# Moving the causal mask, the state decay and a gating product of a chunked scan from GpSimd to VectorE, and the loop edge of TensorE by one tile

## The chip, the cores and the metric

The program runs on one core of a Trainium2 chip. The metric is the device time of one execution in microseconds (us). A core has TensorE (PE, with its weight loads as PEld), VectorE (DVE), ScalarE (ACT), GpSimd (POOL) and SyncE (SP, which here only issues transfers). Each has its own instruction stream; they meet through semaphores.

## The reference

One layer of a hybrid model over 1152 tokens (128 context tokens and 1024 latent ones), model width 1024, all float32:

```
h    = adaLN(rmsnorm(x))
proj = h @ w_in                        # one wide projection
xbc  = silu(depthwise_conv5(xbc))      # inputs of the SSD mixer
cs   = cumsum(dt * a)                  # per chunk of 128 tokens, 32 heads, 2 directions
decay[i,j] = exp(cs[i] - cs[j]) where i >= j, else 0
y_diag = (C @ B^T * decay) @ (dt * x)  # inside a chunk
state_c = exp(cs_end) * state_{c-1} + contrib_c
y      = y_diag + exp(cs) * (C @ state) + d * x      # forward scan + backward scan
y      = rmsnorm(y * silu(z)) @ w_ssd_out
o      = hgrn2(q, f, i)                # a second recurrent mixer, 8 heads, 2 directions
x     += gate * ((g1 * y + g2 * o) @ w_out)
x     += gate * swiglu_ffn(adaLN(rmsnorm(x)))
```

Outputs are the tokens after a last norm and the final states of both mixers for the context.

## The kernel before

Four stages follow each other: `setup` (modulation vectors, normalised input), `mixers` (projection and both scans), `merge_and_ffn`, `last_norm`. The change lies in `mixers`.

`mixers` works on eight groups. A group is four SSD heads (two tiles of 128 channels) and one HGRN head. TensorE projects one weight tile against three token blocks of 384 columns; one such unit is 24 matmuls (three products of split float32 operands times eight slices of the contraction) and writes one of two PSUM banks. Stage A of a group has 18 slots: in slot k TensorE runs unit k (`project`) and then its part of the SSD scan (`ssd(g, k)`). Stage B has 18 more slots with the units that make the next group's SSD inputs, and the HGRN scan. Each of the other engines runs its own part of slot k in the order of its own stream: its `ssd(g, k)`, then the evacuation of unit k (`a_evac`), then in some slots a conversion of the next weight tile (`high` on ScalarE, `low` on VectorE, the latter in slots 1, 4, 7, 10, 13 and 16).

The SSD scan has nine chunks of 128 tokens. For chunk c, with the slot in which each engine does it:

- SyncE loads `cumb[:, c % 3]`, the cumulated log decay of 4 heads and 2 directions along the free axis, the same on all 128 partitions (`load_cum`, line 606; three buffers). The loads of chunks 4, 5 and 6 stand in its queue behind a weight load that waits for VectorE's `low` of slot 7, those of chunks 7 and 8 behind one that waits for the `low` of slot 10.
- GpSimd, slot c + 4: two `affine_select` put -1e30 where the mask forbids (line 1649).
- ScalarE, slot c + 5: eight exponentials with a bias per partition (line 1038).
- VectorE, slot c + 5: adds the two directions (line 1354) and multiplies by C B^T out of PSUM (line 1358) into `mm`.
- TensorE, slot c + 6: products with `mm`, and with the forward and backward states (lines 758 to 772). It first waits for `y_made` of chunk c - 1, since the banks are shared.
- VectorE, slot c + 7: puts the parts together (lines 1330, 1333, 1338), updates the forward state `s_f` (line 1336, after GpSimd has scaled it, line 1646) and counts `y_made`.
- TensorE, slot c + 7: transposes the sum (line 781). VectorE, slot c + 8: adds d * x (line 1344). GpSimd, slot c + 8: multiplies by the gate `z_t` (line 1655).

Nothing is reordered at run time; each stream is in order. Groups 0 to 6 run in a hardware loop (`Fori`) on every engine. The loop is cut in the middle of stage A: its body begins at slot 9 of a group (`EDGE`), goes through stage B and ends with slots 0 to 8 of the next group, so that its back edge is jumped six times, in the middle of the SSD scans of groups 1 to 6. Groups 0 and 7 have no jump there. On TensorE the cut is one unit later than on the others: `early_a` projects unit 9 ahead of the edge, and `late_a` begins with `ssd(g, 9)`.

## Time and profile before

| | |
|---|---|
| median of 3 runs | 3353.09 us (3352.7 to 3355.25) |
| the profiled execution, its own time | 3353.09 us |
| its span | 3351.3 us |
| TensorE busy | 3222.5 us (96%) |
| VectorE busy | 1613.6 us (48%) |
| ScalarE busy | 1246.0 us (37%) |
| GpSimd busy | 693.1 us (21%) |

The span is that of the instructions in the trace; the execution's own time has 1.8 us more around it. A kernel whose TensorE is busy all the time can hide anything the other engines do, as long as what TensorE waits for is there when it comes to it; so what counts is when things are ready and not how busy an engine is on average.

### The profile page before, as it was taken

Reading aid. Unit: us, or ns where it says so; the run is one execution under the profiler, and the core shown is the slowest. Engines: PE = TensorE matmul, PEld = TensorE weight load, DVE = VectorE, ACT = ScalarE, POOL = GpSimd, SP = SyncE. Lnnn points to the kernel's source line nnn. Section 1 sums busy time; section 2 is a strip of 40 time slices with the busy share of each in tenths; the row PEclk is TensorE's granted clock in tenths of the full one; section 3 lists DMA queues with packets and bytes.
Section 4 is the critical chain, followed back from the end, with each engine's and each line's share of the span. In section 5 each row is a group of like instructions: output and inputs, shape, how many; then the busy total and the mean of one; then the engine's idle time right before and its main releaser. Section 6 shows DMA issues by size and latency. Waiting matters only on the chain. (4 is left out here: it accounts for less than half of the span.)

```text
span 3351.3 us, 53945 instructions
## 1 busy us (share of the span) xinstructions
PE 3222.5 (96%) x18968; PEld 3081.5 (92%) x18968; DVE 1613.6 (48%) x2786; ACT 1246.0 (37%) x2334; POOL 693.1 (21%) x887
## 2 busy tenths in 40 slices
PE   7879999999999999999999998999989999999997
PEld 2379999999999999999999997999979999999997
DVE  1474666746757568466674533344343222232233
ACT  4434545445355453554545533212242201210213
POOL 0003424514344234342451430000210000000000
PEclk9989999999999999999999998999989999999998
DMA  8411212222122122221221224442311111111112
GB/s 310 138 54 53 88 44 71 73 60 90 37 74 75 44 73 71 61 89 44 71 73 56 84 67 152 136 131 82 91 47 45 39 38 50 38 44 44 38 36 77
DMA packets 295784, 250.53 MB, mean 75 GB/s; under 512 B 11432, under 2 KB 268432, under 8 KB 295568
## 3 DMA queue, kind: packets, MB, share of 16 engines
q1 hardware_dynamic: 250752, 197.43, 18.9%
q10 hardware_dynamic: 44816, 50.35, 4.8%
q8 instruction: 120, 1.97, 0.2%
q14 instruction: 96, 0.79, 0.1%
HBM read 211.26 MB, written 36.47 MB: 74 GB/s over the span
## 5 line engine op out<-in xcount | busy, mean ns | idle before, releaser
L706 PE MATMUL bank<-h_hi,w_hi 128*128 128x384 f32 (+1 forms) x2520 | 877.5, 348 | 32.6 <-DVE z_t L1298 16.7
L706 PE MATMUL bank<-h_hi,w_lo 128*128 128x384 f32 (+1 forms) x2520 | 847.0, 336 | 0.0
L706 PE MATMUL bank<-h_lo,w_hi 128*128 128x384 f32 (+1 forms) x2520 | 846.4, 336 | 0.0
L1855 PE MATMUL bank<-a_hi,v_hi 128*128 128x384 f32 x1440 | 491.1, 341 | 31.4 <-DVE a_lo L2066 11.5
L706 PEld LDWEIGHTS bank<-h_hi,w_hi 128*128 128x128 f32 (+1 forms) x2520 | 474.4, 188 | 39.6 <-DVE z_t L1298 17.0
L1855 PE MATMUL bank<-a_lo,v_hi 128*128 128x384 f32 x1440 | 486.1, 338 | 0.0
L1855 PE MATMUL bank<-a_hi,v_lo 128*128 128x384 f32 x1440 | 485.7, 337 | 0.0
L706 PEld LDWEIGHTS bank<-h_lo,w_hi 128*128 128x128 f32 (+1 forms) x2520 | 474.7, 188 | 3.7
L706 PEld LDWEIGHTS bank<-h_hi,w_lo 128*128 128x128 f32 (+1 forms) x2520 | 473.6, 188 | 1.2
L1679 POOL TENSOR_TENSOR kq<-kq,fg 128x384 f32<-128x384 f32 x288 | 282.7, 1012 | 274.4 <-PE bank L823 273.0
L1855 PEld LDWEIGHTS bank<-a_hi,v_hi 128*128 128x128 f32 x1440 | 273.5, 190 | 44.9 <-issue 34.4
L1855 PE MATMUL bank<-b_hi,v_hi 128*128 128x384 f32 x912 | 304.7, 334 | 0.4 <-DVE v_lo L1956 0.4
L1855 PE MATMUL bank<-b_hi,v_lo 128*128 128x384 f32 x912 | 304.6, 334 | 0.0
L1855 PE MATMUL bank<-b_lo,v_hi 128*128 128x384 f32 x912 | 304.6, 334 | 0.0
L1292 DVE SCALAR_TENSOR_TENSOR acc<-bank,taps,acc 128x372 f32<-128x372 f32 (+5 forms) x512 | 249.4, 508 | 89.6 <-ACT acc L950 79.2
L1855 PEld LDWEIGHTS bank<-a_lo,v_hi 128*128 128x128 f32 x1440 | 274.5, 191 | 0.0
L1855 PEld LDWEIGHTS bank<-a_hi,v_lo 128*128 128x128 f32 x1440 | 274.2, 190 | 0.0
L1878 ACT ACTIVATE v_hi<-raw 128x1024 fp32r<-128x1024 f32 x99 | 104.8, 1059 | 300.3 <-PE bank L1855 294.2
L1038 ACT ACTIVATE cumb<-cumb,tok_g 128x128 f32<-128x128 f32 x576 | 176.0, 389 | 78.3 <-POOL cumb L1649 57.4
L2011 DVE TENSOR_TENSOR small<-small,bank 128x384 f32<-128x384 f32 x66 | 36.6, 554 | 296.3 <-PE bank L1855 296.3
L1855 PEld LDWEIGHTS bank<-b_hi,v_hi 128*128 128x128 f32 x912 | 171.2, 188 | 0.7 <-issue 0.7
L1855 PEld LDWEIGHTS bank<-b_lo,v_hi 128*128 128x128 f32 x912 | 171.2, 188 | 0.0
(250 smaller groups left out, 4432.4 us busy)
## 6 DMA issues: line engine op xcount, KB each, us to landing
raw<-in_w_in SPq DMA_DIRECT2D x104, 512.0 KB, 3.8
cumb<-cum_scratch SPq DMA_DIRECT2D x72, 512.0 KB, 5.6
raw<-in_ffn_w SPq DMA_DIRECT2D x60, 512.0 KB, 3.7
ada<-in_ada_w SPq DMA_DIRECT2D x12, 2048.0 KB, 9.4
small<-gate_scratch ACTq DMA_DIRECT2D x72, 192.0 KB, 2.4
gate_scratch<-th ACTq DMA_DIRECT2D x48, 192.0 KB, 1.9
y_scratch<-x_t SPq DMA_DIRECT2D x8, 1152.0 KB, 4.4
small<-y_scratch ACTq DMA_DIRECT2D x48, 192.0 KB, 2.4
```

The source lines that it names most:

```text
L706: last = pe.matmul(out, w[i][:, k, 0:cols_n], h[:, k, blk(hb)], start=(k == 0 and j == 0), stop=(k == KT - 1 and j == 2))
L1038: last = act.activation(e, e, ACT.Exp, bias=tok_g[:, 0, c, r:r + 1])
L1292: ins = dve.scalar_tensor_tensor(out, src, taps[:, ti, j:j + 1], out, ALU.mult, ALU.add)
L1679: ins = pool.tensor_tensor(v, v, w.broadcast_to([P, 2, n, s]), ALU.mult)
L1855: last = pe.matmul(banks[3 * s + b][:, 0:BW], wp[s][:, k, :], operand[ap][:, k, blk(b)], start=(k == 0 and j == 0), stop=(k == kt - 1 and ...
L1878: act.activation(w_hi[s][:, :, :], raw[s][:, :, :], ACT.Copy).then_inc(w_high, 1)
L2011: dve.tensor_tensor(tmp[b][:, :], gate[b][:, :], bank, ALU.mult).then_inc(freed, 1)
```

## The change

1. The mask. The two `affine_select` of GpSimd are gone. VectorE instead takes the minimum of the loaded 128x1024 tile and a value per partition and head (at the end of its `ssd(g, k)`, for chunk k - 4). After the exponentials, in place of the addition of the two directions, it writes by two predicated copies of 128x512: one side of the diagonal from the backward half, and the diagonal from `dts_g`, the sum of both directions' dt. The product with C B^T stays.
2. The decay of the forward state `s_f` (128x256) and the product with the gate `z_t` (128x256) move from GpSimd to VectorE. TensorE's transposes now wait for that product (`yt_made`), not for the update before it.
3. TensorE's cut moves from behind unit 9 to behind `ssd(g, 8)`: the loop body now begins with `project(9)`. The order of its matmuls is the same.
4. Once, before the groups: a third small transfer (128 KB) that ScalarE and VectorE wait for, a conversion of it to the mask type (128x256), nine small matmuls (64 rows, 32 columns) and one evacuation (128x288) to make `dts`. Per group, GpSimd gathers `dts_g` (128x36).

The core of the diff:

```
@@ sync: once
+            sp.dma_start(acc[0][:, 0:2 * P], m["sides_in"].rearrange("p d i -> p (d i)")).then_inc(cols_in, 16)
@@ tensor, ssd(g, k)
                     if c > 0:
-                        pe.wait_ge(x_upd.sem, x_upd.at(g, c))
+                        pe.wait_ge(yt_made.sem, yt_made.at(g, c))
@@ tensor: once
+            for c in range(NC):
+                pe.matmul(S[4][:, c * 32:(c + 1) * 32], dt_c[0:64, chunk(c)], cst[0:64, K_FOLD:K_FOLD + 32],
+                          start=True, stop=True)
@@ tensor: the cut
-            def early_a(g):
-                for k in range(EDGE):
-                    project(g, k // NB, k % NB, k % NB)
-                    ssd(g, k)
-                project(g, EDGE // NB, EDGE % NB, EDGE % NB)
-
-            def late_a(g):
-                for k in range(EDGE, SLOTS):
-                    if k > EDGE:
-                        project(g, k // NB, k % NB, k % NB)
+            def stage_a(g, slots):
+                for k in slots:
+                    project(g, k // NB, k % NB, k % NB)
                     ssd(g, k)
...
-            early_a(0)
+            early, late = range(0, EDGE), range(EDGE, SLOTS)
+            stage_a(0, early)
             with pe.Fori(0, G - 1) as g:
-                late_a(g)
+                stage_a(g, late)
...
-                early_a(g + 1)
+                stage_a(g + 1, early)
@@ scalar
-                    wait(side_ready, g, c + 1)
+                    wait(cap_ready, g, c + 1)
...
-            act.wait_ge(cols_in, 32)
+            act.wait_ge(cols_in, 48)
...
+            act.activation(dts[:, :, :].rearrange("p c r -> p (c r)"), S[4][:, 0:288], ACT.Copy)
@@ vector, ssd(g, k)
                         wait(yt_ready, g, c)
+                        if c < NC - 1:
+                            ch.add(dve.tensor_tensor(heads(s_f[:, :]), heads(s_f[:, :]),
+                                                     per_head(dec_g[:, c, 0:HPG]), ALU.mult))
...
-                            wait(sf_scaled, g, c)
...
-                        ins = dve.scalar_tensor_tensor(x_t[:, e, chunk(c)], x_t[:, e, chunk(c)],
...
-                    ins.then_inc(x_upd.sem, 1)
+                        ch.add(dve.scalar_tensor_tensor(x_t[:, e, chunk(c)], x_t[:, e, chunk(c)],
...
+                    ch.wait(dve)
+                    dve.tensor_tensor(x_t[:, :, chunk(c)], x_t[:, :, chunk(c)], z_t[:, :, chunk(c)],
+                                      ALU.mult).then_inc(yt_made.sem, 1)
...
-                    ch.add(dve.tensor_tensor(v[:, 0:512], v[:, 0:512], v[:, 512:1024], ALU.add))
+                    dve.sem_inc(merge_clear, 1)
+                    ch.add(dve.copy_predicated(v[:, 0], side[0], v[:, 1]))
+                    ch.wait(dve)
+                    dve.sem_inc(merge_clear, 1)
+                    ch.add(dve.copy_predicated(v[:, 0], side[1], both))
                     ch.wait(dve)
...
+                if 4 <= k < 4 + NC:
+                    c = k - 4
+                    dve.wait_ge(cum_in[c % 3], g * 48 + 16 * (c // 3 + 1))
+                    v = cumb[:, c % 3, :].rearrange("p (r i) -> p r i", i=P)
+                    cap = tok_g[:, 3, c, :].rearrange("p (r a) -> p r a", a=1).broadcast_to([P, 8, P])
+                    dve.tensor_tensor(v, v, cap, ALU.min).then_inc(cap_ready.sem, 1)
@@ vector: once
+            dve.wait_ge(cols_in, 48)
+            dve.tensor_copy(sides[:, :, :].rearrange("p d i -> p (d i)"), acc[0][:, 0:2 * P]).then_inc(sides_ok, 1)
@@ gpsimd, ssd(g, k)
-                    scaled(s_f[:, :], s_f[:, :], dec_g[:, c, 0:HPG]).then_inc(sf_scaled.sem, 1)
...
-                        ins = pool.affine_select(v, v, [[0, HPG], [sign, P]], ALU.is_ge, far, base=0,
-                                                 channel_multiplier=-sign)
-                    ins.then_inc(side_ready.sem, 1)
...
-                    pool.tensor_tensor(x_t[:, :, chunk(c)], x_t[:, :, chunk(c)], z_t[:, :, chunk(c)],
-                                       ALU.mult).then_inc(yt_made.sem, 1)
```

## Rows read from the trace of the kernel before

**Rows 1.** The page, part 1: busy time of each engine.

```profile
PE 3222.5 (96%) x18968; PEld 3081.5 (92%) x18968; DVE 1613.6 (48%) x2786; ACT 1246.0 (37%) x2334; POOL 693.1 (21%) x887
```

**Rows 2.** Windows: slots 3 to 12 of group 1, and around one pause of TensorE.

```profile
core 0: us, PE busy (x) PEld busy (x) DVE busy (x) ACT busy (x) POOL busy (x), PEclk, DMA share, GB/s
506.30:564.80 58.50, 57.98 (x356) 56.04 (x355) 36.38 (x68) 30.25 (x86) 26.75 (x40) 1.00 0.27 86
263.80:266.20 2.40, 0.00 (x0) 0.00 (x0) 0.00 (x0) 2.38 (x6) 0.00 (x0) 1.00 0.00 0
266.50:269.80 3.30, 3.30 (x12) 3.30 (x12) 0.00 (x0) 0.00 (x0) 1.52 (x11) 0.50 0.00 0
```

**Rows 3.** Timeline of TensorE, group 1 (slots 8, 9, 12) and group 7 (8, 12).

```profile
start us, us, engine line op out<-in xcount [idle before <-releaser]
534.29 1.00 PE L758 MATMUL bank<-xb,mm 128*128 128x64 f32 x8
...
541.53 0.48 PE L746 MATMUL bank<-c_t,b_t 128*128 128x128 f32 x2 [0.48 <-issue]
542.06 1.10 PE L758 MATMUL bank<-xb,mm 128*128 128x64 f32 x8
...
562.58 1.00 PE L758 MATMUL bank<-xb,mm 128*128 128x64 f32 x8
...
1842.29 1.00 PE L758 MATMUL bank<-xb,mm 128*128 128x64 f32 x8
...
1869.55 1.00 PE L758 MATMUL bank<-xb,mm 128*128 128x64 f32 x8
```

**Rows 4.** Timeline of VectorE, group 1, slots 5 to 10, and one later edge.

```profile
516.81 0.69 DVE L1354 TENSOR_TENSOR cumb<-cumb 128x512 f32<-128x512 f32 x1 [2.56 <-ACT cumb L1038]
...
522.42 0.69 DVE L1354 TENSOR_TENSOR cumb<-cumb 128x512 f32<-128x512 f32 x1 [3.14 <-ACT cumb L1038]
...
528.45 1.22 DVE L1260 TENSOR_TENSOR w_lo<-raw,w_hi 128x1024 fp32r<-128x1024 f32 x1
...
534.80 0.55 DVE L1380 SCALAR_TENSOR_TENSOR q_t<-th,bank 128x384 f32<-128x384 f32 x1 [0.85 <-ACT th L985]
540.07 0.69 DVE L1330 TENSOR_TENSOR t_off<-bank,tok_g 128x512 f32<-128x512 f32 x1 [4.72 <-issue]
...
541.92 0.60 DVE L1344 SCALAR_TENSOR_TENSOR x_t<-x_t,vec_g,bank 128x128 f32<-128x128 f32 x2
542.44 0.69 DVE L1354 TENSOR_TENSOR cumb<-cumb 128x512 f32<-128x512 f32 x1
...
543.76 0.55 DVE L1380 SCALAR_TENSOR_TENSOR s_t<-th,bank 128x384 f32<-128x384 f32 x1
...
549.93 1.22 DVE L1260 TENSOR_TENSOR w_lo<-raw,w_hi 128x1024 fp32r<-128x1024 f32 x1
...
1410.97 0.69 DVE L1330 TENSOR_TENSOR t_off<-bank,tok_g 128x512 f32<-128x512 f32 x1 [3.74 <-issue]
```

**Rows 5.** Timeline of ScalarE, group 1, slots 4 and 5.

```profile
512.17 0.47 ACT L1029 ACTIVATE xb<-bank 128x384 f32<-128x384 f32 x1
514.32 2.45 ACT L1038 ACTIVATE cumb<-cumb,tok_g 128x128 f32<-128x128 f32 x8 [1.68 <-POOL cumb L1649]
```

**Rows 6.** Timeline of GpSimd, group 1: the masks of chunks 4 and 7.

```profile
536.06 1.22 POOL L1649 TENSOR_SCALAR_AFFINE_SELECT cumb<-cumb 128x512 f32<-128x512 f32 x2 [4.96 <-DMA cumb<-cum_scratch]
...
557.25 1.22 POOL L1649 TENSOR_SCALAR_AFFINE_SELECT cumb<-cumb 128x512 f32<-128x512 f32 x2 [4.67 <-DMA cumb<-cum_scratch]
```

**Rows 7.** The loop's branch on TensorE (line 901) and VectorE (1545), min/median/max in ns.

```profile
L901 PEldq COMPARE_BRANCH  x7: 83/3427/3769, 537.9 to 1845.9; - x7
L1545 DVEq COMPARE_BRANCH  x7: 55/63/63, 534.9 to 1842.9; - x7
```

**Rows 8.** Durations of single instructions by tile, min/median/max in ns.

```profile
L1438 DVE COPY_PREDICATED at<-masks,bank x168: 568/589/620, 389.2 to 1970.0; 128x384 f32<-128x384 uint8 x168
L1313 DVE TENSOR_TENSOR kq<-kq,dec_g x56: 424/686/849, 283.9 to 1826.1; 128x256 f32<-128x256 f32 x56
```

**Rows 9.** Timelines ahead of the groups: ScalarE's start of `mixers`, TensorE's transposes of dt.

```profile
148.13 0.63 ACT L1151 ACTIVATE w_hi<-raw 128x512 fp32r<-128x512 f32 x1 [15.16 <-DMA cols<-in_ssd_a_log]
...
260.82 0.77 PE L878 MATMUL bank<-cst,q_t 64*128 64x64 f32 x9
...
265.72 0.46 ACT L1188 ACTIVATE dec<-bank 128x288 f32<-128x288 f32 x1
```

More of the change, by code:

```diff
@@ L51 @@
 TURN_SLOT, SUM_SLOT, O_SLOT = 12, 13, 15
-ACT_ROUND, DVE_ROUND, DT_ACT, DT_DVE = 10, 109, 6, 16
+ACT_ROUND, DVE_ROUND, DT_ACT, DT_DVE = 10, 143, 6, 16
 def level(i):
@@ L130, with build @@
 K_ID, K_ONE = 0, 128
-K_EPS, K_EPS4, K_1, K_W = 256, 257, 258, 260
-def build(nc, cst_in, masks_in, x_prompt, x_sample, c_in, state_ssm, state_hgrn, c_ctx, norm_mix_w, norm_ffn_w,
+K_FOLD, K_EPS, K_EPS4, K_1, K_W = 256, 288, 289, 290, 292
+def build(nc, cst_in, sides_in, masks_in, x_prompt, x_sample, c_in, state_ssm, state_hgrn, c_ctx, norm_mix_w, norm_ffn_w,
           ada_w, ada_b, w_in, ssd_conv_w, ssd_conv_b, ssd_dt_bias, ssd_a_log, ssd_d, ssd_norm_w, hgrn_norm_w,
@@ L471, in mixers @@
     dec_g = sb("dec_g", [P, NC, 8], F32, scope)
+    dts = sb("dts", [P, NC, 32], F32, scope)
+    dts_g = sb("dts_g", [P, NC, HPG], F32, scope)
     taps = sb("taps", [P, 4, TAPS + 1], F32, scope)
     vec_g = sb("vec_g", [P, 5], F32, scope)
+    sides = sb("sides", [P, 2, P], U8, scope)
     cols = sb("cols", [64, 4], F32, scope)
@@ L513, in mixers @@
     bank_free = [sem("bank_free0"), sem("bank_free1")]
-    cols_in, reset_ok = sem("cols_in"), sem("reset_ok")
+    cols_in, sides_ok, reset_ok = sem("cols_in"), sem("sides_ok"), sem("reset_ok")
     taps_ok = sem("taps_ok")
@@ L907, in _ @@
                     hgrn(g, k)
-                early_a(g + 1)
+                stage_a(g + 1, early)
             g = G - 1
-            late_a(g)
+            stage_a(g, late)
             for k in range(8 * NB):
@@ L1352, in ssd @@
                         wait(y_ready, g, c - 1)
-                    v = cumb[:, c % 3, :]
-                    ch.add(dve.tensor_tensor(v[:, 0:512], v[:, 0:512], v[:, 512:1024], ALU.add))
+                    v = cumb[:, c % 3, :].rearrange("p (d h i) -> p d h i", d=2, i=P)
+                    side = [sides[:, a:a + 1, :].broadcast_to([P, HPG, P]) for a in range(2)]
+                    both = dts_g[:, c, :].rearrange("p (h a) -> p h a", a=1).broadcast_to([P, HPG, P])
+                    dve.sem_inc(merge_clear, 1)
[3 more added lines that the diff above has]
+                    ch.add(dve.copy_predicated(v[:, 0], side[1], both))
                     ch.wait(dve)
@@ L1583, in some @@
                 return v[(slice(None),) * (len(v.shape) - 1) + (cut,)]
-            far = pool.to_reg(-1e30)
             def gather_taps(g):
@@ L1609, in gather_group @@
                 pool.tensor_copy(vec_g[:, 2:4], some(vec[:, V_SSDN:V_SSDN + 16], g * 2, 2))
+                pool.tensor_copy(dts_g[:, :, :], some(dts[:, :, :], g * 4, 4))
                 pool.tensor_copy(vec_g[:, 4:5], some(vec[:, V_HGRN:V_HGRN + 8], g, 1)).then_inc(grp_ready, 1)
@@ L1629, in ssd @@
                     ins.then_inc(xp_ready.sem, 1)
-                if 8 <= k < 6 + NC:
-                    c = k - 7
-                    wait(y_ready, g, c + 1)
-                    scaled(s_f[:, :], s_f[:, :], dec_g[:, c, 0:HPG]).then_inc(sf_scaled.sem, 1)
                 if 5 <= k < 5 + NC:
@@ L1642, in ssd @@
                     scaled(xp[:, c % 2, :], xb[:, c, 0:GW], tok_g[:, 1, c, 0:4]).then_inc(xp_ready.sem, 1)
-                if 4 <= k < 4 + NC:
-                    c = k - 4
-                    pool.wait_ge(cum_in[c % 3], g * 48 + 16 * (c // 3 + 1))
-                    pool.sem_inc(side_clear, 1)
-                    for d, sign in ((0, 1), (1, -1)):
-                        v = cumb[:, c % 3, d * 512:(d + 1) * 512].rearrange("p (h i) -> p h i", i=P)
-                        ins = pool.affine_select(v, v, [[0, HPG], [sign, P]], ALU.is_ge, far, base=0,
-                                                 channel_multiplier=-sign)
-                    ins.then_inc(side_ready.sem, 1)
-                if 8 <= k < 8 + NC:
-                    c = k - 8
-                    wait(x_upd, g, c + 1)
-                    pool.tensor_tensor(x_t[:, :, chunk(c)], x_t[:, :, chunk(c)], z_t[:, :, chunk(c)],
-                                       ALU.mult).then_inc(yt_made.sem, 1)
             def hgrn(g, k):
@@ L2169, in constants @@
         masks[:, lv] = (apart >= 1 << lv) & (apart < 2 << lv)
+    sides = np.zeros((P, 2, P), np.float32)
+    sides[:, 0] = i[None, :] < i[:, None]
+    sides[:, 1] = i[None, :] == i[:, None]
+    cst[:, K_FOLD:K_FOLD + 32] = i[:, None] % 32 == np.arange(32)[None, :]
     cst[:, K_EPS], cst[:, K_EPS4], cst[:, K_1] = EPS, 4 * EPS, 1
-    return cst, masks
+    return cst, sides, masks
 def kernel(**inputs):
@@ L2179 @@
     nc = bacc.Bacc("TRN2", target_bir_lowering=False, num_devices=1, dynamic_dma_scratch_size=1024)
-    arrays = dict(zip(("constants", "chunk_masks"), constants(np)))
+    arrays = dict(zip(("constants", "causal_masks", "chunk_masks"), constants(np)))
     for name in _INS:
```

10 lines of the change are left out of this document (4 added, 6 removed).

## The prediction

> **What bounds the kernel now.** I read the page's busy table first: TensorE is busy for 96% of the span, VectorE for 48%, GpSimd for 21% [rows 1]. Then the chain of waits and the waits of TensorE by releaser; both say only that TensorE hardly waits inside the mixers. So I took the first half of stage A of group 1, the stretch that the change touches, by windows: of 58.50 us TensorE is busy 57.98, VectorE 36.38, GpSimd 26.75, at the full clock [rows 2]. TensorE sets the time, and VectorE has 22 us to spare there on average. The average does not decide; the latest moment at which VectorE may deliver does. That moment is read from two timelines. TensorE begins the products of slots 8, 9 and 12 at 534.29, 542.06 and 562.58, and in group 7, which has no jump, slots 8 to 12 take 1869.55 - 1842.29 = 27.26 us, so 6.8 us a slot [rows 3]. Each of these starts waits for `y_made` of the slot, the first thing that VectorE does in it.
>
> Two things on VectorE stand out. At the loop's edge it stops: the evacuation of slot 8 starts at 534.80, and the next instruction at 540.07, 5.27 us later, put down to "issue"; the shortest such gap of the six is 3.74 + 0.56 = 4.30 us [rows 4]. The branch record itself is 0.06 us on VectorE; on TensorE it is 3.43 us (median) [rows 7], of which 0.48 us shows as a pause of the matmuls [rows 3], because the sequencer reaches the branch while queued matmuls still run. Second, GpSimd, not VectorE, sits out the late loads of the decays: chunk 4 arrives at 536.06 after 4.96 us of idling, chunk 7 at 557.25 after 4.67 us [rows 6]. Both loads hang on VectorE's `low`: the one of slot 7 ends at 528.45 + 1.22 = 529.67, 6.39 us before chunk 4 is there, the one of slot 10 at 551.15, 6.10 us before chunk 7 is [rows 4, 6].
>
> **What the change costs, part by part.** All steps in us. Back to back, VectorE's next instruction begins about 0.09 before the end shown, and 0.03 after it where it needs the result.
>
> *Removed from VectorE:* the addition of the two directions, 0.72 from start to start (of 1.32 for addition and product, 542.44 to 543.76, so the product is 0.60) [rows 4].
>
> *Added to VectorE in each slot:* (a) the minimum over 128x1024: `low` has that shape, 1.22 alone [rows 4], 1.13 in a row. (b) Two predicated copies of 128x512. The nearest row is the 128x384 one of line 1438, 0.589 [rows 8]; scaled by columns as an upper bound it is 0.785, and the addition with the same 512 columns, 0.69, is the lower bound [rows 4]. I take 0.71, and with the wait on each and the semaphore step ahead of each 0.84, so 1.68 for both. (c) The state decay, 128x256: 0.42 undisturbed [rows 8], 0.33 in a row. (d) The gate product, 128x256, the same 0.33, and 0.12 for the new wait ahead of it.
>
> A slot of VectorE without `low` is now 3.69 (540.07 to 543.76 [rows 4]) - 0.72 + 1.13 + 1.68 + 0.33 + 0.45 + 0.47 (evacuation) = 7.03, against TensorE's 6.8; with `low` it is 8.16. The slots with everything in them are 8 to 12. So VectorE does not merely lose slack, it becomes the slower engine for five slots. Its `y_made` comes 1.85 + 0.08 (rest of the last part) + 0.33 + 0.04 = 2.3 after its slot begins.
>
> *Slots 5 to 7, by hand.* The minimum of chunk 0 fits in slot 4, and ScalarE is free at 512.6 [rows 5]; its eight exponentials take 2.45 [rows 5], to 515.05. Product and copies 1.68 + 0.60 = 2.28, to 517.35; minimum of chunk 1, to 518.5; exponentials, to 521.0; 2.28, to 523.3; minimum, to 524.45; exponentials, to 527.0; 2.28, to 529.3; minimum, to 530.5; evacuation and `low`, to 532.2. That is 2.5 later than now. It is less than the added work of three slots, 3 x (2.28 + 1.13 - 1.32) = 6.3, because VectorE idled 2.56 and 3.14 there for the exponentials [rows 4]. Nothing on TensorE is late yet: `y_made` of slot 8 comes at 532.2 + 2.3 = 534.5, against 534.29.
>
> *Slot 8 and the edge.* SyncE's loads move with `low`: chunk 4 arrives at 532.2 + 6.39 = 538.6. VectorE now waits for it itself, and what is queued behind that wait is the evacuation of slot 8, the jump, and `y_made` of slot 9. The jump can begin once the minimum is sent off; the gap from there is 4.2 to 5.2 [rows 4], 4.7 taken. VectorE begins slot 9 at 538.7 + 4.7 = 543.4. TensorE's own jump is late too: it now comes straight after `ssd(8)`, whose last wait (`yt_made`) is satisfied about 1.1 after `y_made`, at 535.5. With 3.4 for the branch [rows 7] unit 9 starts at 539.1 rather than at 536.6, and ends at 543.3. That 2.4 is hidden behind VectorE's `y_made` of slot 9 at 543.4 + 2.3 = 545.7, against 542.06 now.
>
> *Slots 9 to 12.* From 543.4: slot 9 7.03, slot 10 8.16. In slot 11 the minimum of chunk 7 waits for its load, 6.10 after the `low` of slot 10, then 1.13 + 0.47: 7.7. Slot 12 begins at 566.3 and `y_made` comes at 568.6. TensorE begins that product at 562.58 now [rows 3]: **6.0 us lost per group with an edge**, six groups, 36.0.
>
> *Groups 0 and 7* have no jump: slot 9 begins at 538.6 + 1.13 + 0.47 = 540.2, `y_made` of slot 12 comes 25.2 later at 565.4, and TensorE without a jump would be there at 534.29 + 27.26 = 561.55 [rows 3]: **3.9 us each**, 7.8. From slot 13 on the minimum is gone and VectorE is just in time: slot 12's rest is 4.4 and the next `y_made` comes at 575.3, TensorE's product at 568.6 + 6.6.
>
> *Once.* The third small transfer delays ScalarE's start [rows 9] by one issue, 0.6 to 1; nine matmuls like those of line 878 take 0.6 and the evacuation of 128x288 0.3 to 0.46 [rows 9], both on the path, since TensorE waits for them. Together 1.5 to 3, 2.2 taken.
>
> *At nothing:* GpSimd's gather of `dts_g` lies in its idle time of slots 0 and 1, 0.2 us if uncovered. What GpSimd no longer does gives nothing back, as TensorE never waited for it by more than fractions of a us.
>
> **The sum:** 36.0 + 7.8 + 2.2 = 46.0 on the span of 3351.3, so 3397.3, and 1.8 around it: **3399 us**. The profiled execution's own time, 3353.09, is the median of the runs.
>
> **A rule weighed against the rows.** Line 1313 takes 0.42 alone and up to 0.85 [rows 8] when GpSimd's own product runs at the same moment. The Trainium skill ("SBUF — State Buffer", Who interferes with whom) says that a VectorE instruction with two SBUF inputs and a GpSimd instruction that reads SBUF take turns at one read interface. By that rule the minimum, the copies, the decay and the gate product are all exposed to the one GpSimd product that is left in each slot, and the sum would be that of the first rival below; the trace shows the effect for line 1313 and cannot show how often the new instructions meet it.
>
> **The rivals.**
> 1. *Collisions, or dearer copies.* Each slot of VectorE from 7 to 12 loses a further 0.42 (0.85 - 0.42 [rows 8]): 6 x 8 x 0.42 = 20, 3419; if two instructions a slot are hit, or the copies cost 0.2 more each, 3440. For it: the added instructions have two SBUF inputs. Against: GpSimd has one 0.61 us product left per slot, and VectorE runs behind it.
> 2. *Only the edge.* VectorE keeps up (the copies at the lower bound, instructions overlapping more than I take), chunk 4 arrives at 536.06 as now. Then TensorE's exposed jump decides: unit 9 at 539.1, its product at 543.6 against 542.06, 1.5 x 6 = 9, with 2.2 once 3364. Against: it needs 0.25 us less work in each VectorE slot and no delay of `low`.
> 3. *Not slower.* VectorE's 22 us of idle time [rows 2] take all of it, `y_made` of slot 9 is there before 542.06 and the sequencer of TensorE passes the branch as early as now. What is left is 2.2: 3355. It decides if the minimum of chunk 4 is sent off before 535 and VectorE restarts by 539.8. Nothing in the timelines allows it, since the load alone comes at 536.06 [rows 6]. With the edge pauses of TensorE gone as well (0.5 x 6) it would be at 3352, and a real gain needs a step that I don't see.
>
> A pause of TensorE can also cost clock: after one of 2.4 us the next 3.3 us ran at a granted clock of 0.50, the lower of its two levels (1.2 GHz) [rows 2], which costs 1.7. After the edge TensorE waits for VectorE anyway, which covers it; uncovered it is 1.7 x 6 = 10, inside the range.
>
> **How the numbers follow.** Forecast 0.62; rival 1 0.17; rival 2 0.11; rival 3 0.10. The forecast's own range is 3385 to 3420, from 0.1 us more or less per slot (5 us), the gap at the edge between 4.2 and 5.2 (3 us each way), the single costs and the clock. The range is 3366 to 3436. The measurement tells differences from about 0.2%, 6.7 us. Slower by more: forecast, rivals 1 and 2, and little of rival 3, 0.89; within 0.2%: 0.07; faster: 0.04.
>
> **What would show it.** In the trace of the changed kernel: predicated copies of 0.69 to 0.79 and a minimum near 1.22; TensorE waiting on line 758 for VectorE's line 1338 in slots 9 to 12, about 2 in slot 9 and about 1 in slots 11 and 12; a first pause before unit 9 of 2 to 3 us put down to "issue"; VectorE waiting for the transfer of chunks 4 and 7; stage B unchanged; a period of 224 us rather than 218 for the edge groups. It is wrong if the idle of TensorE is not in slots 9 to 12, if the copies are far from 0.7, or if the jump on VectorE overlaps its wait for chunk 4.

## The result, and the profile after

| | before | after |
|---|---|---|
| median | 3353.61 us (3352.7 to 3355.25, 4 runs) | 3411.21 us (3410.46 to 3411.71, 4 runs) |
| the profiled execution, its own time | 3353.09 | 3413.49 |
| its span | 3351.3 | 3411.7 |

The kernel after is slower: the ratio is 1.0171, with a 95% interval from 1.0153 to 1.0188. That is 57.6 us between the medians, and 60.4 us between the two profiled spans; the profiled execution of the kernel after took 2.3 us more than the median of its kernel. The kernel before, run again beside each of the three batches of experiments, had medians of 3355.1, 3355.3 and 3354.5 us, so kernels of different batches that differ by less than 2 us are not told apart.

The page's busy table of the kernel after:

```profile
PE 3239.8 (95%) x18986; PEld 3096.5 (91%) x18986; DVE 1786.8 (52%) x3059; ACT 1250.5 (37%) x2335; POOL 492.1 (14%) x623
```

Against [rows 1], VectorE has gained 173 us of work and GpSimd has lost 201. TensorE is busy 17 us longer with 18 more matmuls, so a part of the loss lies in slower matmuls and not in waiting: over the six periods with a jump it works 218.2 us a period rather than 216.2, 12 us of the loss in all. TensorE's waits in `mixers`, by releaser (total us, times, longest), after:

```profile
PE bank L709 <- issue: 26.2, 6, 4.6
PE bank L761 <- DVE t_off L1341: 16.8, 20, 1.2
```

Of the 20 waits for VectorE, eight are in slot 8, one in each group (8.2 us in all), and eight in slot 12; slots 9 and 11 have theirs only in groups 0 and 7.

The timeline of TensorE after, group 1, slots 7 to 12, with the first matmul of unit 9 at 549.72 (line 761 is line 758 of before):

```profile
534.63 1.00 PE L761 MATMUL bank<-xb,mm 128*128 128x64 f32 x8
...
542.68 1.07 PE L761 MATMUL bank<-xb,mm 128*128 128x64 f32 x8 [1.08 <-DVE t_off L1341]
...
549.72 0.68 PE L709 MATMUL bank<-h_hi,w_hi 128*128 128x384 f32 x1 [4.39 <-issue]
...
555.63 1.00 PE L761 MATMUL bank<-xb,mm 128*128 128x64 f32 x8
...
562.44 1.00 PE L761 MATMUL bank<-xb,mm 128*128 128x64 f32 x8
...
569.32 1.08 PE L761 MATMUL bank<-xb,mm 128*128 128x64 f32 x8
...
576.86 1.08 PE L761 MATMUL bank<-xb,mm 128*128 128x64 f32 x8 [0.47 <-DVE t_off L1341]
```

From slot 8 to slot 12 it takes 576.86 - 542.68 = 34.18 us, where [rows 3] have 562.58 - 534.29 = 28.29: 5.9 lost. Another 1.25 is lost ahead of it, since slot 7 lasts 8.05 rather than 6.8. The same timeline in group 7, which has no jump:

```profile
1896.15 1.08 PE L761 MATMUL bank<-xb,mm 128*128 128x64 f32 x8 [1.08 <-DVE t_off L1341]
...
1926.36 1.08 PE L761 MATMUL bank<-xb,mm 128*128 128x64 f32 x8 [0.46 <-DVE t_off L1341]
```

30.21 us where [rows 3] have 27.26. The clock around the jump, by windows, after:

```profile
541.80:549.70 7.90, 2.64 (x16) 2.23 (x16) 5.40 (x10) 1.93 (x8) 0.61 (x1) 0.98 0.81 262
549.70:553.10 3.40, 3.38 (x11) 3.39 (x12) 1.34 (x3) 0.63 (x3) 0.00 (x0) 0.53 0.07 22
553.10:555.60 2.50, 2.50 (x17) 2.50 (x16) 2.43 (x7) 0.00 (x0) 0.00 (x0) 1.00 0.00 0
```

In the first window TensorE works 2.64 of 7.90 us; in the next it is busy throughout, but at a granted clock of 0.53, close to the lower of its two levels (1.2 GHz), which costs 1.6 us; then it is back at full speed. Read in steps of 1.7 us, every one of the six jumps is followed by such a stretch, of 3.4 us four times and of 6.8 us twice. In the kernel before there is none in these groups. The first window also shows the DMA engines 81% busy.

VectorE after, group 1, slots 6 to 12 (1377 is the minimum, 1362 and 1365 the predicated copies, 1332 the first instruction of a slot, 1397 the evacuation, 1261 `low`):

```profile
530.66 1.50 DVE L1377 TENSOR_TENSOR cumb<-cumb,tok_g 128x1024 f32<-128x1024 f32 x1
...
537.09 1.68 DVE L1377 TENSOR_TENSOR cumb<-cumb,tok_g 128x1024 f32<-128x1024 f32 x1
...
539.15 1.21 DVE L1261 TENSOR_TENSOR w_lo<-raw,w_hi 128x1024 fp32r<-128x1024 f32 x1
540.28 0.41 DVE L1332 TENSOR_TENSOR kq<-kq,dec_g 128x256 f32<-128x256 f32 x1
...
543.43 0.72 DVE L1362 COPY_PREDICATED cumb<-sides,cumb 128x512 f32<-128x512 uint8 x1
544.31 0.73 DVE L1365 COPY_PREDICATED cumb<-sides,dts_g 128x512 f32<-128x512 uint8 x1 [0.15 <-DVE cumb L1362]
...
546.63 1.22 DVE L1377 TENSOR_TENSOR cumb<-cumb,tok_g 128x1024 f32<-128x1024 f32 x1 [0.86 <-DMA cumb<-cum_scratch]
547.77 0.55 DVE L1397 SCALAR_TENSOR_TENSOR q_t<-th,bank 128x384 f32<-128x384 f32 x1
551.73 0.42 DVE L1332 TENSOR_TENSOR kq<-kq,dec_g 128x256 f32<-128x256 f32 x1 [3.41 <-issue]
...
558.77 0.41 DVE L1332 TENSOR_TENSOR kq<-kq,dec_g 128x256 f32<-128x256 f32 x1
...
566.92 0.42 DVE L1332 TENSOR_TENSOR kq<-kq,dec_g 128x256 f32<-128x256 f32 x1
...
572.84 1.23 DVE L1377 TENSOR_TENSOR cumb<-cumb,tok_g 128x1024 f32<-128x1024 f32 x1 [0.44 <-DMA cumb<-cum_scratch]
...
574.45 0.42 DVE L1332 TENSOR_TENSOR kq<-kq,dec_g 128x256 f32<-128x256 f32 x1
```

Slots 9, 10 and 11 take VectorE 7.04, 8.15 and 7.53 us. GpSimd's one product in each slot, in the same stretch, after:

```profile
530.47 0.61 POOL L1631 TENSOR_TENSOR xp<-xb,tok_g 128x256 f32<-128x256 f32 x1 [3.49 <-PE bank L769]
537.07 0.61 POOL L1631 TENSOR_TENSOR xp<-xb,tok_g 128x256 f32<-128x256 f32 x1 [5.98 <-PE bank L775]
```

It lies beside the two long minimums, which take 1.50 and 1.68 where the others take 1.22. The branches at the loop's end, and SyncE's loads beside them, after:

```profile
L901 PEldq COMPARE_BRANCH  x7: 83/5671/5927, 543.8 to 1897.2; - x7
```

```profile
541.14 5.12 SPq L608 DMA_DIRECT2D cumb<-cum_scratch  x3
```

TensorE's branch has gone from 3.43 us [rows 7] to 5.67. In group 1 it starts at 543.8, while the three loads of 512 KB are being issued (541.14 to 546.26); in the kernel before they had been issued by 534.4, and TensorE's branch came at 537.9.

What the branch waits for can be followed in the DMA queues. Queue q8, of the kind "instruction", moves packets of 16 KB, and in each of the six jumps exactly one of them starts while TensorE's branch is running. By queue (packets, MB, share of the 16 engines) in the kernel after, from the start of the branch on, 543.8 to 546.8:

```profile
q1 hardware_dynamic: 275, 0.92, 97.4%
q14 instruction: 1, 0.01, 0.6%
```

and 546.8 to 548.2, which is where the packet comes:

```profile
q8 instruction: 1, 0.02, 4.0%
```

In the kernel before, the branch starts at 537.9 and the packet stands in 538.8 to 539.9:

```profile
q8 instruction: 1, 0.02, 5.9%
```

Where the 60.4 us are, cut at the start of slot 8's product (groups 0, 1 and 7, and the end of the span):

| stretch | before | after | more |
|---|---|---|---|
| up to slot 8 of group 0 | 317.27 | 320.71 | 3.4 |
| to slot 8 of group 1 (no jump) | 217.02 | 221.97 | 5.0 |
| six groups with a jump | 6 x 218.00 | 6 x 225.58 | 45.5 |
| group 7 from slot 8, and all later stages | 1509.0 | 1515.5 | 6.5 |

### The profile page after: what moved, and what is told of

It is laid out like the page before. It is cut to its first block and busy times, and to the rows that moved or that the text cites. A ratio compares the mean times of both kernels' runs of the same rounds, so it can differ in the third digit from the quotient of the medians.

```text
span 3411.7 us, 54070 instructions
## 1 busy us (share of the span) xinstructions
PE 3239.8 (95%) x18986; PEld 3096.5 (91%) x18986; DVE 1786.8 (52%) x3059; ACT 1250.5 (37%) x2335; POOL 492.1 (14%) x623
## 3 DMA queue, kind: packets, MB, share of 16 engines
q8 instruction: 120, 1.97, 0.2%
## 5 line engine op out<-in xcount | busy, mean ns | idle before, releaser
L709 PE MATMUL bank<-h_hi,w_hi 128*128 128x384 f32 (+1 forms) x2520 | 882.5, 350 | 59.8 <-issue 26.2
```

The costliest lines, as they stand in the source:

```text
L709: last = pe.matmul(out, w[i][:, k, 0:cols_n], h[:, k, blk(hb)], start=(k == 0 and j == 0), stop=(k == KT - 1 and j == 2))
```

## The experiments

Two theories stood at first. **V:** VectorE's chain of work in slots 5 to 12 sets the loss, and TensorE's own jump lies hidden beside it. **T:** TensorE's jump, now 5.7 us long and in an uncovered place, sets it. The first four kernels undo or do one part each.

**1. Without part 3** (the after kernel, with TensorE's cut one unit later again, as in before). `early_a` is the function of the kernel before, which ends with `project(9)`; its definition and its two other calls come back too:

```
-                stage_a(g + 1, early)
+                early_a(g + 1)
```

> The changed kernel with part 3 undone: TensorE's cut is behind unit 9 again. Theory V: in the changed kernel TensorE waits 0.47 us for VectorE in slot 12 of group 1 although it has paused 4.4 us before, so VectorE's chain ends the stretch in any case and the cut is worth nearly nothing: 3405 to 3411, with the waits for VectorE back in slots 9 to 12. Theory T: the pauses of 4.4 us go and the time with them: 3385 to 3395.

Measured: 3409.58 us, ratio 1.0162 (1.0146 to 1.0178). TensorE's pauses put down to "issue" fall from 26.2 to 11.3 us, its waits for VectorE rise from 16.8 to 24.4, and the half-speed stretches get longer (five of 6.8 us and one of 3.4). Undoing the cut buys 1.6 us, which is within the noise: V, not T. At the edge of group 1 TensorE now waits twice, without part 3:

```profile
552.24 0.48 PE L749 MATMUL bank<-c_t,b_t 128*128 128x128 f32 x2 [1.79 <-issue]
...
554.59 1.75 PE L761 MATMUL bank<-xb,mm 128*128 128x64 f32 x7 [1.87 <-DVE t_off L1347]
```

**2. Part 3 alone** (the before kernel with `stage_a` in place of `early_a` and `late_a`):

```
-                early_a(g + 1)
+                stage_a(g + 1, early)
```

> The kernel before with part 3 alone: TensorE's cut lies behind ssd(g, 8), all masks and products stay on GpSimd. Theory V (VectorE's chain of work sets the loss of the change, TensorE's jump is covered by it): here nothing covers the jump, but it is the 3.4 us one of before, begins about 3.5 us earlier, and costs 1 to 1.5 us more than now in each of six groups: 3359 to 3363. Theory T (TensorE's own jump has become dear, 5.7 us in the changed kernel, because of where it now stands): pauses of 3 to 4.5 us ahead of unit 9 and some half-speed clock behind them: 3370 to 3382. No effect: 3353.

Measured: 3369.2 us, ratio 1.0040 (1.0027 to 1.0054). Alone the cut costs 14 us against the before runs of the same chip (3355.1), just under what T said and 6 us more than V said. TensorE's pause ahead of unit 9 and the clock behind it, part 3 alone, timeline and then windows:

```profile
540.74 0.51 PE L706 MATMUL bank<-h_hi,w_hi 128*128 128x384 f32 x1 [2.18 <-issue]
```

```profile
540.90:544.20 3.30, 3.30 (x11) 3.30 (x12) 2.94 (x7) 1.72 (x6) 1.33 (x3) 0.51 0.03 7
```

The sum is 13.4 us of pauses (3.1 before), and five half-speed stretches of 3.4 us, which cost 8.5; that makes 10.3 + 8.5 = 18.8, against 20.6 between the spans. This execution was the slowest of the five, 4.6 us above their median. So the cut has a price of its own; that it is not seen in the kernel after because VectorE is late there anyway is argued here, and experiment 9 bears it out.

**3. Part 2 alone** (decay of `s_f` and gate product on VectorE, masks and cut as before):

```
-                    scaled(s_f[:, :], s_f[:, :], dec_g[:, c, 0:HPG]).then_inc(sf_scaled.sem, 1)
+                            ch.add(dve.tensor_tensor(heads(s_f[:, :]), heads(s_f[:, :]),
+                                                     per_head(dec_g[:, c, 0:HPG]), ALU.mult))
...
-                    pool.tensor_tensor(x_t[:, :, chunk(c)], x_t[:, :, chunk(c)], z_t[:, :, chunk(c)],
+                    dve.tensor_tensor(x_t[:, :, chunk(c)], x_t[:, :, chunk(c)], z_t[:, :, chunk(c)],
```

> The kernel before with part 2 alone: state decay and gate product on VectorE, masks on GpSimd, the cut as before. A slot of VectorE is 4.94 us against 6.8. Theory V: only y_made of slot 9, behind the jump, is 0.33 us later: 2 us, 3353 to 3357. If the two products are worth their own time in each slot (0.78 us x 8 x 8): 3400.

Measured: 3355.38 us, ratio 1.0001 (0.9992 to 1.0011). Nothing, as expected.

**4. Parts 1 and 4 alone** (minimum, copies, `dts`; the decay, the gate product and the cut as before):

```
+                    ch.add(dve.copy_predicated(v[:, 0], side[0], v[:, 1]))
...
+                    ch.add(dve.copy_predicated(v[:, 0], side[1], both))
...
+                    dve.tensor_tensor(v, v, cap, ALU.min).then_inc(cap_ready.sem, 1)
```

> The kernel before with part 1 (and 4) alone: minimum and predicated copies on VectorE, the state decay and the gate product stay on GpSimd, the cut as before. A slot of VectorE is about 6.3 us, less than TensorE's 6.8, so by theory V only the edge costs: the late load of chunk 4, the jump and y_made of slot 9, some 3.5 to 4 us in six groups, with 2.2 once and 1 to 2 of clock: 3376 to 3384, and next to nothing in groups 0 and 7. If the added instructions cost through collisions with GpSimd's three products instead: waits in slots 10 to 12 of all eight groups too, 3390 or more.

Measured: 3410.19 us, ratio 1.0158 (1.0143 to 1.0174). V's number was missed by 26 us, and the other case, waits in slots 10 to 12 of all eight groups, is not what the trace shows either: groups 1 to 6 wait in slots 8 and 9, and by 0.18 us at most in slot 12. Collisions there are. Where the work that part 2 moves stays on GpSimd, it meets VectorE's copies. The second copy, min/median/max in ns, in this kernel:

```profile
L1368 DVE COPY_PREDICATED cumb<-sides,dts_g x72: 730/982/1010, 303.2 to 1933.9; 128x512 f32<-128x512 uint8 x72
```

and in the kernel after:

```profile
L1365 DVE COPY_PREDICATED cumb<-sides,dts_g x72: 731/736/745, 301.6 to 1934.5; 128x512 f32<-128x512 uint8 x72
```

But 0.25 us on one copy lengthens VectorE's slot only to 6.47 (6.3 expected), still under 6.8; the slots with `low` take 7.63, and the one that waits for chunk 7 takes 7.79, so that groups 0 and 7, for which nothing was expected, lose 3.7 and 3.6. Most of the 26 us lies at the edge. TensorE's branch takes 4.6 to 6.1 us, TensorE then waits for VectorE in slot 9, and stretches of 3.4 to 10.2 us at half speed follow in all six jumps; group 3, slot 9, in this kernel:

```profile
1004.09 1.97 PE L762 MATMUL bank<-xb,mm 128*128 128x64 f32 x8 [2.97 <-DVE t_off L1346]
```

Over the six periods TensorE works 17 us longer than in the kernel before (1314.1 against 1296.9), where 1 to 2 of clock were expected. The mask costs as much alone as all parts together. Part 2 adds 0.85 us of work per slot to VectorE and takes away a collision and GpSimd's share of the chain; in the sum it changes nothing that can be measured here either.

After these runs two questions were open: how much of the loss comes from the edge, and why TensorE's branch is longer. The next kernels move the edge or the loads.

**5. After, with the decays loaded earlier.** SyncE issues the loads of chunks 4 to 6 ahead of the weight load that waits for the `low` of slot 7, and those of chunks 7 and 8 ahead of the later one.

```
-                load_a(g, 5)
-                for c in (4, 5, 6):
+                for c in (3, 4, 5, 6):
                     load_cum(g, c)
+                load_a(g, 5)
+                load_cum(g, 7)
+                load_cum(g, 8)
...
-                    if t == 1:
-                        load_cum(g, 7)
-                        load_cum(g, 8)
```

> The kernel after, with SyncE issuing the loads of decay chunks 4 to 6 ahead of the weight load that waits for the low of slot 7, and those of chunks 7 and 8 ahead of the later weight load. Theory V (VectorE's chain sets the loss): its landing waits of 0.86 (chunk 4) and 0.44 (chunk 7) go, 1.3 us in each edge group and about as much in groups 0 and 7, so 3411.2 - 8 x 1.3 = 3401, range 3397 to 3405, with the half-speed windows as they are. Theory D (the transfers that run beside the jump are what makes TensorE's branch 5.7 us long): the branch comes back towards 3.4 to 4.5 us as well, the pause ahead of unit 9 falls from 4.4 to under 3, one half-speed window of 3.4 us goes in most groups: 3388 to 3397. Neither of the two: 3409 or more.

Measured: 3388.3 us, ratio 1.0098 (1.0082 to 1.0113). 23 us are won by the order of a queue, as theory D said. VectorE at the edge of group 1, early loads:

```profile
544.65 1.22 DVE L1372 TENSOR_TENSOR cumb<-cumb,tok_g 128x1024 f32<-128x1024 f32 x1
545.79 0.55 DVE L1392 SCALAR_TENSOR_TENSOR q_t<-th,bank 128x384 f32<-128x384 f32 x1
547.29 0.42 DVE L1327 TENSOR_TENSOR kq<-kq,dec_g 128x256 f32<-128x256 f32 x1 [0.96 <-issue]
```

From evacuation to the next slot are 1.50 us, where the kernel after has 551.73 - 547.77 = 3.96. Two things work together. VectorE's branch comes at 544.26 here, 2.0 us before its queued work ends, since no wait for a landing holds its sequencer; and it restarts 3.0 us after the branch, in all six jumps (2.98 to 3.14), where no load has been issued in the 5 us ahead of it, the next one being 0.6 us behind it; the kernel after takes 3.8 to 5.3. TensorE's branch and SyncE's load nearest to it, early loads:

```profile
L896 PEldq COMPARE_BRANCH  x7: 83/3858/3991, 542.7 to 1874.6; - x7
```

```profile
544.90 0.33 SPq L608 DMA_DIRECT2D cumb<-cum_scratch  x1
```

The branch is back at 3.86 us; its pause ahead of unit 9 is 2.71 in place of 4.39, and three jumps of six keep a half-speed stretch.

**6. Before, with the same early loads**, as the control (the diff of experiment 5 in the kernel before):

> The kernel before with the same early loads of the decays. In this kernel GpSimd sits out the landings and TensorE does not wait for it by more than fractions of a us, so every theory says no change, 3351 to 3355; if it is slower by more than 3 us the early loads hold back weight loads, and the result of the kernel after with early loads has to be read with that cost on it.

Measured: 3356.77 us, ratio 1.0006 (0.9997 to 1.0015). No change that can be measured (3351 to 3355 was expected), so the 23 us belong to the after kernel.

**7. After, without part 3, with early loads** (the diffs of experiments 1 and 5 together):

> The kernel after without part 3, with the early loads, the loop still cut at slot 9. Theory D (the transfers beside the jump stretch the restart of VectorE and the branch of TensorE, and the rest is VectorE's chain): VectorE's gap at the edge is about 1 us, the pauses of TensorE 1.1 in six groups (as in the kernel before with early loads), waits 10 to 20 in all, no half-speed window: 3372 to 3382. Rival (the jump costs VectorE 4 us wherever transfers run, and part 3 hid it): 3395 or more.

Measured: 3395.62 us, ratio 1.0121 (1.0104 to 1.0138). That is 7 us slower than with the cut kept, and D's number (3372 to 3382) was missed. VectorE's gap at the edge is 1.00 us as D said, but TensorE's branch, one unit later, meets a load again. TensorE's branch, then SyncE's two loads, then the pause in group 1, in this kernel:

```profile
L902 PEldq COMPARE_BRANCH  x7: 83/5743/5845, 546.0 to 1885.5; - x7
```

```profile
545.56 0.33 SPq L608 DMA_DIRECT2D cumb<-cum_scratch  x1
546.14 0.46 SPq L597 DMA_DIRECT2D raw<-in_w_in  x1
```

```profile
551.58 0.48 PE L744 MATMUL bank<-c_t,b_t 128*128 128x128 f32 x2 [2.41 <-issue]
```

The rival's number was reached, but not for its reason. Over the fourteen traces TensorE's branch goes with the loads as follows. No 512 KB load issued from 3.8 us ahead of it to its end (before, and three kernels with the loop cut at slot 3): 3.3 to 3.8 us. The last one 2.4 to 2.8 us ahead (experiments 3, 6 and 8): 3.4 to 4.2. The first one 2.2 us behind its start (experiment 5): 3.3 to 4.0. The last one 0.1 to 0.7 us ahead (experiments 1, 2 and 4): 4.3 to 6.1. Loads on both sides: 3.1 us ahead and 1.9 us behind its start 4.2 to 5.0 (experiment 12), within 2.2 us (after) or 0.4 us (experiment 7) 5.3 to 5.9.

In all 84 jumps of these traces exactly one 16 KB packet of q8 starts within TensorE's branch, takes 0.9 to 1.5 us, and the branch ends 1.3 to 1.6 us behind it. What differs is when it starts: 0.9 to 1.2 us behind the start of the branch in the kernel before, 2.9 to 3.6 in the kernel after, 1.0 to 1.5 in experiment 5. So the branch is long because its packet starts late, and moving the loads alone takes that away. The jumps of the other engines don't explain it: ScalarE's and GpSimd's branches stand 2.3 and 6.7 us ahead of TensorE's in the kernel after and in experiment 5 alike, and VectorE's is nearer in the latter (1.5 us behind it rather than 2.6 to 3.1). That q8 is TensorE's is inferred from this agreement. How the loads hold the packet up stays open: how busy the DMA engines are does not decide it by itself, as they are as busy in the first 1.5 us of the branch in experiment 6, where the packet starts after 1.1 to 1.7 us.

**8. After, with the loop cut at slot 3**, ahead of the SSD scan:

```
-EDGE = 9
+EDGE = 3
```

> The kernel after, with the loop cut at slot 3 instead of slot 9, so that the back edge lies ahead of the SSD scan on every engine. Theory E (most of what an edge group loses is the edge: VectorE's restart and TensorE's late jump fall where VectorE has no slack, and half-speed clock follows): each of the eight groups now loses only what groups 0 and 7 lose, 3.2 us, and the single costs of 2.2 to 4 stay: 3353.6 + 8 x 3.2 + 4 = 3383, range 3374 to 3390; periods of 221 to 222 us; TensorE waits on line 761 in slots 8, 9, 11 and 12 of 0.5 to 1.1 each and no half-speed window in stage A. Theory C (VectorE's work in slots 8 to 12 sets the loss, the place of the jump does not matter): 3405 to 3413, periods still near 225.5.

Measured: 3409.94 us, ratio 1.0161 (1.0146 to 1.0177). This is theory C's number, but the trace does not show C's picture: TensorE's waits for VectorE are 29.7 us over 32 places, four in each group, and 12.4 us of "issue" pauses at the new edge, with four half-speed stretches behind them. So part 3 seems to have a price at slot 3 as well; experiment 9 measures it.

**9. The same without part 3** (with the diff of experiment 1):

> The kernel after without part 3 (TensorE's cut again one unit later) and with the loop cut at slot 3: no jump inside the SSD scan, and TensorE's jump behind a unit of 24 matmuls. By the ledger (a kernel's time is the before's plus TensorE's pauses at the jump, plus its waits for VectorE's parts, plus half of the length of its half-speed windows, plus 4 of single costs): pauses as in the kernel before (3.3 in all, nothing on top), waits as with the cut at slot 3 (29.7 in all, 3.7 in each of eight groups), no half-speed window in stage A: 3355.3 + 30 + 4 = 3389, range 3384 to 3394. If VectorE's load in slots 8 to 12 costs more than those waits show: 3400 or more.

Measured: 3396.46 us, ratio 1.0126 (1.0109 to 1.0143). 13.5 us less, about the price of part 3 alone (14, experiment 2). It is 7.5 us more than expected and lies between the two ranges on record. The expectation summed only the waits that the view of waits lists; the next kernel shows what that leaves out.

**10. The same with early loads as well** (with the diffs of experiments 1 and 5):

> The same with the early loads of the decays as well: VectorE's landing waits of 0.62 (chunk 4) and 0.95 (chunk 7) go, so that each group keeps 3.7 - 1.6 = 2.1 of waits: 3355.3 + 17 + 4 = 3376, range 3371 to 3381. If the landing waits are not on the path (VectorE only waits there for what it would have waited for anyway): 3386 or more.

Measured: 3382.63 us, ratio 1.0083 (1.0067 to 1.0100), 14 us less, but 6.6 more than expected and again between the two ranges. What the list of waits leaves out is seen in the slot lengths. TensorE, group 1, slots 7 to 12, in this kernel:

```profile
536.13 1.00 PE L756 MATMUL bank<-xb,mm 128*128 128x64 f32 x8
...
544.20 1.08 PE L756 MATMUL bank<-xb,mm 128*128 128x64 f32 x8 [1.08 <-DVE t_off L1342]
...
551.20 1.08 PE L756 MATMUL bank<-xb,mm 128*128 128x64 f32 x8
...
558.21 1.08 PE L756 MATMUL bank<-xb,mm 128*128 128x64 f32 x8
...
566.35 1.07 PE L756 MATMUL bank<-xb,mm 128*128 128x64 f32 x8 [1.12 <-DVE t_off L1342]
...
573.37 1.08 PE L756 MATMUL bank<-xb,mm 128*128 128x64 f32 x8
```

8.07, 7.00, 7.01, 8.14 and 7.02 us: TensorE goes at VectorE's pace of 7.03 and 8.16, and the 0.2 us of three slots stand in no wait. With jump, late loads and TensorE's cut out of the way, VectorE's work by itself costs 8.07 + 29.17 - 5 x 6.81 = 3.2 us a group, 25 us in all (by the periods, 220.6 against 217.8 in experiment 11, it is 2.8 a group, 23 in all). With the loop cut at slot 3 the change loses about as much as at slot 9, and experiments 8 to 10 take that loss apart, in this order: part 3 13, the late loads 14, and 28 for VectorE's work and the single costs.

**11. Before, with the loop cut at slot 3** (the diff of experiment 8 in the kernel before):

> The kernel before, with the loop cut at slot 3 instead of slot 9. Theory E: the kernel before loses at its edge only the pauses of TensorE put down to issue, 0.5 us in each of six groups, and no clock, so 3350 to 3354, periods of 217.5 to 218.1. Rival: before's edge also costs through VectorE's restart and the late chunk 4, hidden in the clock and the waits that the page does not list: 3340 to 3349. If the jump at slot 3 falls where TensorE's sequencer is not ahead of its matmuls, pauses of 3 us and half-speed windows appear: 3365 or more.

Measured: 3354.64 us, ratio 0.9998 (0.9989 to 1.0007). No change: where VectorE has slack, the place of the jump costs nothing that can be measured.

**12. After, without the minimum.** ScalarE waits for the transfer itself, and its exponentials take `tok_g[:, 3]` as bias in place of `tok_g[:, 0]`; the clamp is left out and the decays are other numbers.

```
-                    wait(cap_ready, g, c + 1)
+                    act.wait_ge(cum_in[c % 3], g * 48 + 16 * (c // 3 + 1))
...
-                    dve.tensor_tensor(v, v, cap, ALU.min).then_inc(cap_ready.sem, 1)
```

> The kernel after without VectorE's minimum: ScalarE waits for the transfer itself, and its exponentials take the other per-partition value as bias, so that all values stay small; the decays are not those of the reference. Everything else, part 3 too, stays. VectorE's work per slot falls by 1.13 to 1.7, to 5.9, below TensorE's 6.8. If VectorE's load makes the loss, the waits for it fall under 5 in all and what is left is part 3 alone (14 us) and the single costs (4): 3373, range 3366 to 3378, TensorE's branch near 4.5 us. If collisions of the copies with other engines or the late chunks 4 and 7 make it rather than the minimum: 3385 or more.

Measured: 3370.79 us, ratio 1.0050 (1.0033 to 1.0067). This is 40 us less than after for 77 us less work on VectorE. TensorE waits nowhere in stage A for VectorE's parts; 12.0 us of "issue" pauses are left at the jump. 3370.8 is about what part 3 costs alone (3369.2) and the single costs. The copies still take 0.73 to 0.75, so they, the decay and the gate product fit, and the minimum does not. This kernel takes two things away at once, the minimum's time and VectorE's wait for the landing, which moves to ScalarE; it does not tell the two apart. Experiment 10, where no landing is waited for, shows that the work alone is enough to make TensorE wait.

All kernels side by side; the period is from slot 8 of group 1 to slot 8 of group 7, a sixth of it, the pauses and waits are TensorE's in all, and the last column has the length of the half-speed stretches at the six jumps:

| kernel | time | period | "issue" at the jump | waits for VectorE's parts | half speed |
|---|---|---|---|---|---|
| before | 3353.6 | 218.0 | 3.1 | 0.4 | 0 |
| before, early loads | 3356.8 | 218.3 | 5.5 | none | 0 |
| before, cut at slot 3 | 3354.6 | 217.8 | 3.3 | none | 0 |
| part 2 alone | 3355.4 | 218.1 | 5.0 | none | 0 |
| part 3 alone | 3369.2 | 221.0 | 13.4 | 0.5 | 17 |
| after | 3411.2 | 225.6 | 26.2 | 16.8 | 27 |
| without part 3 | 3409.6 | 225.4 | 11.3 | 24.4 | 38 |
| parts 1 and 4 alone | 3410.2 | 225.5 | 12.5 | 23.9 | 41 |
| after, early loads | 3388.3 | 222.0 | 15.0 | 10.4 | 10 |
| without part 3, early loads | 3395.6 | 223.3 | 16.1 | 10.4 | 24 |
| after, cut at slot 3 | 3409.9 | 224.6 | 12.4 | 29.7 | 14 |
| cut at slot 3, without part 3 | 3396.5 | 222.3 | 3.0 | 29.3 | 0 |
| the same, early loads | 3382.6 | 220.6 | 2.4 | 17.0 | 0 |
| after, without the minimum | 3370.8 | 220.0 | 12.0 | none | 10 |

No variant of the change beats the kernel before.

## Why the prediction came out as it did

Forecast 3399 us, measured 3411.2: slower by the mechanism that was predicted and inside the range, with 12 us missing in the sum. By its steps:

**VectorE becomes the slower engine in slots 8 to 12: shown.** Slots of 7.04 and 8.15 us were forecast as 7.03 and 8.16, slot 11 as 7.7 and measured 7.53; the restart of slot 9 comes 9.05 us behind TensorE's slot 8 (forecast 8.9), the loss from slot 8 to slot 12 is 5.9 us (forecast 5.8, and 6.0 with slot 8's lateness). Taking the minimum and its landing waits away (experiment 12) removes every wait for VectorE, and the slots of experiment 10 show TensorE at VectorE's pace. The copies take 0.73 to 0.74 (0.71 taken, within the range given), the minimum alone 1.22.

**Slots 5 to 7, by hand: the mis-sized term.** I took 1.13 us for each minimum and had the `low` of slot 7 end 4.7 us behind the start of TensorE's slot 7; it ends at 540.36, 5.73 us behind it. 0.74 of this is the two minimums of slots 6 and 7, which start beside GpSimd's product and take 0.28 and 0.46 more. So slot 8's product is late by 1.25 us in groups 1 to 7 (0.8 in group 0), where I had 0.2. This is rival 1's mechanism, in slots 6 and 7 only. The rule of the Trainium skill that the prediction weighed ("SBUF — State Buffer", Who interferes with whom) agrees with the trace for these two, and for the second copy of experiment 4, 0.98 beside GpSimd's product and 0.74 without it. In slots 8 to 12 VectorE is late and no longer meets the product, and the minimum is at 1.22. With it the edge groups lose 7.58 a group rather than 6.0, 9.5 us in all: 1.05 of the 1.6 is this lateness, and the rest lies in the groups with the longer half-speed stretch (the period of group 3, with one of 6.8 us, is 226.7, that of group 1, with 3.4, is 225.2).

**Groups 0 and 7: near.** Forecast 3.9 each; group 0 lost 5.0, counted up to slot 8 of group 1, and group 7 2.95 from slot 8 to 12 and 1.25 ahead of it.

**Once: near, with a part forgotten.** TensorE starts 2.2 us later, as forecast (268.42 against 266.23 for the first matmul behind the evacuations), but the half-speed stretch at this pause is 6.8 us long rather than 3.4. It begins 2.3 us before TensorE resumes, so only 4.5 us of work fall into it, and it costs 0.5 more than before; group 0's late slot 8 makes the rest of the 3.4. Behind group 7 there are some 3.6 us more for which I had nothing. The profiled execution was 2.3 above its median, which may be a part of them; the experiments did not follow them.

**The waits forecast for slot 9, 11 and 12: partly wrong.** "About 2 in slot 9 and about 1 in slots 11 and 12" became none in slots 9 and 11 of the groups with a jump, 0.36 to 1.2 in slot 12, and 1.08 in slot 8, where none was forecast. The larger part of TensorE's idle time is the "issue" pause, 26.2 us against 16.8 for VectorE, so the sign "TensorE waiting for VectorE in slots 9 to 12" is met only in part. I had TensorE's jump take 3.4 us and leave a pause of 2 to 3; it took 5.7 and left 4.4, and the half-speed stretch behind it took the rest; the sum had the clock at the edge at nothing, and TensorE works 12 us longer over the six periods, part of which it would have waited for VectorE otherwise. That VectorE "covers" both held only in the sum, and that the sum came out so near is in part luck: TensorE is as late as VectorE in slot 9, and VectorE is again the later one in slot 12. Experiment 1 shows how little room there was: without part 3 the waits for VectorE come back and the time falls by 1.6 us.

**What the prediction did not see is that the jump has no fixed length.** I took 4.7 us for VectorE and 3.4 for TensorE from the kernel before. But the landing wait that it forecast also holds VectorE's sequencer, so that its branch comes 1.5 us before the end of its queued work rather than 2.1 (experiment 5), and the later `low` and part 3 together put three 512 KB loads beside TensorE's branch: the first of them is issued 2.6 us ahead of it rather than 7.4. The page lists the queue that the packets above belong to:

```profile
q8 instruction: 120, 1.97, 0.2%
```

These are 120 packets with 1.97 MB, 16 KB each, which travel by DMA as the loads do. The Trainium skill ("Runtime: NRT & Kernel Launch", Instruction fetch mechanics) says that a taken branch to a page outside the engine's window has to fetch that page by DMA before it goes on. The traces agree, with 3.3 to 3.8 us for the branch where the DMA engines are quiet and 5.3 to 5.9 beside the loads; experiment 5 shows what this and the landing waits are worth together, 23 us. That the packet starts late where loads are issued beside the branch is shown by fourteen traces, and by experiment 5 against the kernel after, in which only the order of the loads differs. By what means they hold it up was not isolated.

Of the rivals, collisions (1) hold in part, as told; only the edge (2) and not slower (3) fell, since VectorE's work alone, without any edge, costs 23 to 25 us.

## What to carry to other kernels

An engine with half its time idle can still be the bound for five slots in a row: add up its work per slot against the pace of the busiest engine, and count the collisions with what is left on the engine that the work came from. A loop's jump is priced with what runs beside it: a wait ahead of it takes away queued work that covers it, and large loads beside it lengthen it, so the order of a queue can be worth much of what an edit costs (23 of 58 us here). And the waits that a view of waits lists are a lower bound of what an engine loses by pace; slot lengths show the rest.

## What the runs showed of the hardware that I had not expected

- TensorE's loop branch took 3.3 to 6.1 us in the same loop, the longer times with 512 KB loads issued beside it. The 16 KB packet within it took 0.9 to 1.5 us each time; it started 0.9 to 3.6 us behind the start of the branch.
- A pause of TensorE of 2.2 us was followed by a granted clock of 0.51 for 3.3 us (experiment 2), one of 4.4 by 3.4 us at 0.53 (after); the pauses of 0.3 to 0.8 us in the kernel before were followed by none, and of the six of 2.0 to 2.7 us in experiment 5 three were.
- A predicated copy of 128x512 takes 0.73 to 0.75 us, and 0.98 beside a product on GpSimd; a minimum of 128x1024 with a broadcast operand takes 1.22, and up to 1.68.
